# Two token chunks of a scan on four array quarters, and loads of 128 rows

## The chip, the cores and the metric

The kernel runs on one core of one Trainium2 chip. TensorE (PE in the profile) multiplies, VectorE (DVE) and ScalarE (ACT) do element-wise work and copy results out of PSUM, GpSimd (POOL) helps, and SyncE (SP) issues most transfers. Each engine works through its own instructions in order, and waits on counters that other engines raise. The metric is the device time of one execution in microseconds (us).

## The reference

A sequence of 1040 tokens (16 learned ones and 1024 of `x`, 1024 features) is normalized and goes through two layers and a last block. A layer has an attention part, a recurrent part that runs over the tokens in both directions, and a mixture of experts:

```python
x = _layer_norm(concat(meta_tokens, x), emb_ln_g, emb_ln_b)
...
def step(S, inp):                       # per head, 8 heads of 64 x 64
    r_t, w_t, k_t, v_t, kk_t, b_t = inp
    sa = jnp.einsum('bhvk,bhk->bhv', S, kk_t)
    S = S * w_t[:, :, None, :] - sa[..., None] * b_t[:, :, None, :] + v_t[..., None] * k_t[:, :, None, :]
    return S, jnp.einsum('bhvk,bhk->bhv', S, r_t)
```

The mixture of experts gives each token the gated sum of two experts' rows, which is added to the token's state and normalized again.

## The kernel before

**Tiles.** The tokens are ten tiles of C = 104, and a tile is two chunks of H = 52. Most loops run over the ten tiles.

**Embedding (0 to 66 us).** SyncE loads the constants, the first tile's x, gain and bias, three more tiles, positions and three slices of w_in; later tiles' loads wait until a buffer of four is free. For each tile VectorE takes the statistics (L313, L314, L316), ScalarE the root (L320), VectorE the affine part (L325, L328, L330); TensorE transposes the tile, ScalarE and VectorE write it as a high and a low part (hT, L536 and L522), and TensorE multiplies it by w_in.

**Scan (about 385 to 1205 us in layer 0, 2275 to 3095 in layer 1).** The recurrence is computed chunk-wise in two directions, d0 forward and d1 backward. A step handles one tile for one direction in 32 phases, which `PHASES` puts into 23 rounds; direction d1 is 11 rounds behind d0. In a round TensorE and VectorE do the phases of one direction, then a piece of attention, then those of the other direction. So a step of each direction takes a period of 23 rounds, 82.4 us; here "the d0 pass" and "the d1 pass" are the stretches in which that direction goes through phases 3 to 14.

Tiles of 128 partitions hold two heads: head 0 in rows 0 to 51 or 63, head 1 from row 64 on. A matmul of 64 rows by 52 or 64 columns uses a quarter of the array, and which quarter follows from the rows of its input and of its output. `ODD` names the two heads' rows. The phases that the change touches:

- Phase 3 turns v (`consts,u` in the profile) to token rows.
- Phase 12 and 13 multiply `kr` by `hb` (32 instructions of 104 columns each; an fp32 product is two instructions). VectorE masks the results to Ab and Ak, one instruction for each chunk (L1506).
- Phase 14 turns `hb` to token rows (`consts,hb`, 64 instructions), ScalarE copies them (hbT, L1413), and a small product `aa,rk` follows.
- Phases 16 to 25 are the levels of a triangular inverse (T, lm, XX), already on four quarters.
- Phases 26 to 31 go through the two chunks in the direction's order, three parts each: right-hand sides rh from state S and tokens, u, and outputs ys with the new S.

The results of a phase are numbered "uses" of two PSUM banks for each direction, taken in turn. `scan_free` lets a use begin when the use two before it has been read by ScalarE (`BY_ACT`) or VectorE:

```python
def scan_free(e, P, li, d, step, use):
    step, use = divmod(USES * step + use - 2, USES)
    if step >= 0:
        e.wait_ge(*P.c("scan_act" if use in BY_ACT else "scan_dve").at(li, d, step, "ev", use))
```

In phases 3 and 12 to 14 both heads of one chunk are issued, then both of the other chunk; both use rows `ODD`, so two quarters are in use.

**Combine (1893 to 1974 us in layer 0, 3825 to 3907 in layer 1).** For each tile SyncE loads two rows of expert results for each token (`ys`, 8 KB a token) and the tile's state (`h`, `t_h`); VectorE adds them (L3013, L3016), ScalarE squares them with a sum (L2890) and takes a root (L2893), VectorE does the affine part, and the next products follow.

Of the kernel before, what the change touches and what calls it, by code (L numbers as in the profile page):

```python
# [437 lines left out]
def embed_mem(P, hT):  # L438
    m = P.emb = Box()
    mark = P.top  # L440
    m.hT = hT
    m.gt, m.bt = P.region(D, "gain"), P.region(D, "bias")
    m.x = [P.region(D, "x") for _ in range(4)]
    m.tmp = [P.region(16, "stat") for _ in range(4)]
    P.top = mark


def embed_norm(P, i):
    m = P.emb
    return Norm(P, (P.c("emb_dve"), P.c("emb_act")), (0, i), m.x[i % 4], C, m.tmp[i % 4], m.gt, m.bt)  # L450
# [8 lines left out]
def embed_sp(e, P):  # L459
    m, T = P.emb, P.T  # L460

    def load(i):
        s = i % 4
        x, into = m.x[s], P.d(f"emb_x{s}_in")
        if i >= 4:
            e.wait_ge(*P.c("emb_pe").at(0, i - 4, 1))
            e.wait_ge(*P.d(f"emb_h{s}_out").at(0, i - 4))
        if i == 0:
            e.dma_start(x[0:NMETA, :], T["meta_tokens"]).then_inc(*into.tick(0, "meta"))
            e.dma_start(x[NMETA:C, :], T["x"][0, 0:C - NMETA, :]).then_inc(*into.tick(0, i))  # L470
        else:
            e.dma_start(x[0:C, :], T["x"][0, C * i - NMETA:C * (i + 1) - NMETA, :]).then_inc(*into.tick(0, i))

    load(0)
    e.dma_start(m.gt[0:C, :], rows(T["emb_ln_g"], C)).then_inc(*P.d("emb_affine_in").tick(0, "g"))
    e.dma_start(m.bt[0:C, :], rows(T["emb_ln_b"], C)).then_inc(*P.d("emb_affine_in").tick(0, "b"))
    for i in range(1, 4):
        load(i)
    positions_sp(e, P)
    for n in range(3):  # L480
        project_load(e, P, 0, n)
    for t in aged(NT, 3):
# [23 lines left out]
def embed_dve(e, P):  # L506
    m, dv, ac = P.emb, P.c("emb_dve"), P.c("emb_act")
    banks_dve(e, P)
    for t in aged(NT, 3):
        if t[0] is not None:  # L510
            e.wait_ge(*P.d(f"emb_x{t[0] % 4}_in").at(0, t[0]))
            embed_norm(P, t[0]).stats_dve(e)
        if t[1] is not None:
            if t[1] == 0:
                e.wait_ge(*P.d("emb_affine_in").end(0))
            embed_norm(P, t[1]).affine_dve(e)
        i = t[2]
        if i is not None:
            for half in range(2):
                s, src = embed_part(P, i, half)  # L520
                e.wait_ge(*ac.at(0, i, "hi", half))
                e.tensor_tensor(s.lo, src, s.hf, ALU.subtract).then_inc(*dv.tick(0, i, "lo", half))  # L522


def embed_act(e, P):
    m, ac = P.emb, P.c("emb_act")
    e.wait_ge(*P.d("consts_in").end(0))
    for r, t in enumerate(aged(NT, 3)):
        if t[0] is not None:
            embed_norm(P, t[0]).sqrt_act(e)  # L530
        i = t[2]
        if i is not None:
            for half in range(2):
                s, src = embed_part(P, i, half)
                e.wait_ge(*P.c("emb_pe").at(0, i, half))
                e.activation(s.hi, src, ACT.Copy).then_inc(*ac.tick(0, i, "hi", half))  # L536
        front_early_act(e, P, 0, r, (7, 9, 10, 11, 11))
# [711 lines left out]
def scan_free(e, P, li, d, step, use):  # L1249

    step, use = divmod(USES * step + use - 2, USES)
    if step >= 0:
        e.wait_ge(*P.c("scan_act" if use in BY_ACT else "scan_dve").at(li, d, step, "ev", use))
# [30 lines left out]
def with_state(ps, m, S, ch, row, terms):  # L1284
    mats = []
    for j in range(4):
        jc, hs = slice(64 * j, 64 * j + 64), slice(H * ch, H * ch + H)
        into = [half_rows(o) if row else crossed(ch, o) for o in range(2)]
        for (q, r), out in zip(ODD, into):
            mats.append((ps[out, jc], m.kr[q, j, row, hs], S[q, j, :], True, False))  # L1290
        for n, (x, y) in enumerate(terms):
            for (q, r), out in zip(ODD, into):
                mats.append((ps[out, jc], x[r, 4 * ch + j, row, :], y[r, jc], False, n == len(terms) - 1))
    return mats

# [10 lines left out]
def scan_pe(e, P, li, d, step, ph):  # L1306
# [11 lines left out]
    if ph == 3:  # L1318
        scan_free(e, P, li, d, step, 2)
        b = scan_bank(P, d, step, 2)  # L1320
        turns(e, P, [(b[r, 256 * ch + 64 * j:256 * ch + 64 * j + 64], rw.v[q, j, half(d, step, ch)])
                   for ch in range(2) for j in range(4) for q, r in ODD]).then_inc(*pe.tick(*key, 2))
    if 12 <= ph < 14:
        e.wait_ge(*dv.at(*key, "kr1" if ph == 12 else "hb0"))
        mat = 1 if ph == 12 else 0
        for ch in range(2):
            use = 2 * ph - 21 + ch
            b, hs = scan_bank(P, d, step, use), slice(H * ch, H * ch + H)
            scan_free(e, P, li, d, step, use)
            mms(e, [(b[r, 2 * H * j:2 * H * j + 2 * H].rearrange("p (a t) -> p a t", a=2),  # L1330
                     m.hb[q, mat, j, hs], m.kr[q, j, :, hs], True, True) for j in range(4) for q, r in ODD]
                ).then_inc(*pe.tick(*key, use))
    if ph == 14:
        for k in range(2):
            b = scan_bank(P, d, step, 7 + k)
            scan_free(e, P, li, d, step, 7 + k)
            turns(e, P, [(b[r, 256 * ch + 64 * j:256 * ch + 64 * j + 64], m.hb[q, k, j, H * ch:H * ch + H])
                       for ch in range(2) for j in range(4) for q, r in ODD]).then_inc(*pe.tick(*key, 7 + k))
# [9 lines left out]
    if 16 <= ph < 26:  # L1348
# [3 lines left out]
        places = [(4 * ch + j, ch, slice(H * j, H * j + H), half_rows(o), crossed(ch, o))  # L1352
# [19 lines left out]
    if ph >= 26:  # L1372
        x, part = divmod(ph - 26, 3)
        ch, S, use = m.chunks[x], m.S[x], 25 + 4 * x
        if part == 0:
            scan_free(e, P, li, d, step, use)
            if x == 0:
                e.wait_ge(*dv.at(*key, "T", 5))
            e.wait_ge(*(dv.at(*key, "fS", x) if step or x else dv.at(li, d, "S0")))
            if x == 0:  # L1380
                e.wait_ge(*ac.at(*key, "ev", 2))
                e.wait_ge(*dv.at(*key, "ev", 6))
            mms(e, with_state(scan_bank(P, d, step, use), m, S, ch, 0, [(m.ak, m.vt[:, ch, :])])).then_inc(
                *pe.tick(*key, use))
        if part == 1:
            b = scan_bank(P, d, step, use + 1)
            scan_free(e, P, li, d, step, use + 1)
            e.wait_ge(*ac.at(*key, "ev", use))
            mms(e, [(b[half_rows(o), 64 * j:64 * j + 64], m.TT[crossed(ch, o), 4 * ch + j, :],
                     m.rh[crossed(ch, o), 64 * j:64 * j + 64], True, True)  # L1390
                    for j in range(4) for o in range(2)]).then_inc(*pe.tick(*key, use + 1))
        if part == 2:
            b = scan_bank(P, d, step, use + 2)
            mats = []
            for j in range(4):
                jc = slice(64 * j, 64 * j + 64)
                mats += [(b[q, jc], m.tm[r, 0, ch, jc], m.vt[r, ch, jc], True, False) for q, r in ODD]
                mats += [(b[q, jc], m.tm[r, 1, ch, jc], m.uu[r, jc], False, True) for q, r in ODD]
# [3 lines left out]
            scan_free(e, P, li, d, step, use + 3)  # L1402
            mms(e, with_state(scan_bank(P, d, step, use + 3), m, S, ch, 1, [(m.ak, m.vt[:, ch, :]), (m.ab, m.uu)])
                ).then_inc(*pe.tick(*key, use + 3))


def scan_act(e, P, li, d, step, ph):
# [12 lines left out]
    if ph == 5:  # L1420
        take(m.vt[0:HP].rearrange("p c n -> p (c n)"), scan_bank(P, d, step, 2)[0:HP, :], 2)
# [11 lines left out]
    if ph == 14:  # L1433
        for k in range(2):
            take(m.tm[0:HP, k, :, :].rearrange("p c n -> p (c n)"), scan_bank(P, d, step, 7 + k)[0:HP, :], 7 + k)
# [4 lines left out]
    if ph >= 26:  # L1440
        x, part = divmod(ph - 26, 3)
        use = 25 + 4 * x
        if part == 0:
            take(m.rh[0:HP, :], scan_bank(P, d, step, use)[0:HP, 0:256], use)
        if part == 1:
            take(m.uu[0:HP, :], scan_bank(P, d, step, use + 1)[0:HP, 0:256], use + 1)
        if part == 2:
            if step and x == 0:
                e.wait_ge(*P.d(f"scan_y{d}_out").at(li, step - 1, 3))
            take(m.ys[0:HP, m.chunks[x], :], scan_bank(P, d, step, use + 3)[0:HP, 0:256], use + 3)  # L1450


def scan_dve(e, P, li, d, step, ph):
# [90 lines left out]
    if ph in (28, 31):  # L1544
# [6 lines left out]
        if x == 0:  # L1551
            e.wait_ge(*ac.at(*key, "f"))
            e.wait_ge(*dv.at(*key, "S", 0))
            shrink(1)

# [37 lines left out]
def scan_sp(e, P, li, d, step, ph):  # L1593
    if ph == 31:
        e.wait_ge(*P.c("scan_act").at(li, d, step, "ev", 32))
# [408 lines left out]
def close_head_pe(e, P, li, n):  # L2004
    rw, pe = P.rw, P.c("clo_pe")
    if n == 0:
        e.wait_ge(*P.c("scan_act").at(li, 0, NT - 1, "ev", 32))
# [819 lines left out]
NY = 3  # L2827
# [85 lines left out]

def combine_rest(e, P, li, i):
    s = combine_slot(li, i)
    e.dma_start(P.com[li].hx[s][0:C, :], P.T["h"][C * i:C * i + C, :]).then_inc(*rows_in(P, li, i).tick(li, i))
# [14 lines left out]
def combine_sp(e, P, li):  # L2931
    m, T = P.com[li], P.T

    def load_sum(i):
# [3 lines left out]
        e.dma_start(m.yv[i % NY][0:C], T["ys"][2 * C * i:2 * C * (i + 1), :].rearrange("(t k) n -> t k n", k=2)  # L2938
# [1158 lines left out]
def sync_program(e, P):  # L4097
    consts_sp(e, P)
# [189 lines left out]
```

## Time and profile before

| | us |
|---|---|
| median of three runs | 5158.15 |
| lowest and highest | 5157.1 and 5162.68 |
| the profiled execution | 5169.19 |
| its span in the trace | 5167.4 |
| TensorE busy | 4683.1 (91%) |
| VectorE busy | 3268.9 (63%) |
| ScalarE busy | 2135.3 (41%) |

The mean granted clock of TensorE in the profiled execution is 0.953 of full speed. Times in the rows count from the start of the span. A busy share is a mean over stages that are limited by different things.

### The profile page before, as it was taken

To read this page: it belongs to the slowest core of one execution; us is meant where nothing else is said; L and a number is where in the kernel's file an instruction comes from. 1 tells how busy PE (TensorE), PEld (TensorE's weight loads), DVE (VectorE), ACT (ScalarE), POOL (GpSimd) and SP (SyncE) were. 2 spreads that over 40 slices of the span, in tenths; PEclk is the share of its full clock that TensorE was granted. 3 is DMA by queue.
4 is the path that set the end of the run, shared out by engine and by line. 5 is a ranking of instruction groups with operands and counts; after the bars stand their busy time and mean duration, and the time that the engine had idled before them with its cause. 6 is when DMAs were issued, how large, how long until landed. Compare 5 with 4: busy or idle time off the path is not lost. (4 is left out here: it accounts for less than half of the span.)

```text
span 5167.4 us, 127572 instructions
## 1 busy us (share of the span) xinstructions
PE 4683.1 (91%) x56134; PEld 3993.5 (77%) x56134; DVE 3268.9 (63%) x4855; ACT 2135.3 (41%) x3915; POOL 1323.8 (26%) x952
## 2 busy tenths in 40 slices
PE   7989999989799969989998989799969988999999
PEld 6888888887588858878888887588857746788887
DVE  6336666568788874456655569788876466562662
ACT  2323333333288853433333333288854153232331
POOL 0013333332244420013333332244421100122221
PEclk9999999999899979999999999899989979999999
DMA  5420111013366664320111013367663002333333
GB/s 146 146 52 19 32 21 32 19 41 109 118 238 254 260 196 126 103 54 20 32 22 30 19 41 109 130 234 262 253 199 91 21 1 90 95 98 122 110 100 104
DMA packets 383082, 536.23 MB, mean 104 GB/s; under 512 B 136483, under 2 KB 306595, under 8 KB 354467
## 3 DMA queue, kind: packets, MB, share of 16 engines
q1 hardware_dynamic: 339714, 488.61, 29.8%
q0 software_dynamic: 41472, 34.21, 2.2%
q8 instruction: 446, 7.31, 0.6%
q10 hardware_dynamic: 1344, 5.24, 0.3%
q14 instruction: 106, 0.86, 0.1%
HBM read 573.01 MB, written 122.09 MB: 135 GB/s over the span
## 5 line engine op out<-in xcount | busy, mean ns | idle before, releaser
L282 PE MATMUL ps<-w_hi,xbT 128*128 128x512 f32 x1536 | 505.4, 400 | 17.7 <-DVE w L2743 17.7
L282 PE MATMUL ps<-hT,w_in 128*128 128x416 f32 (+1 forms) x2736 | 491.9, 338 | 4.1 <-DVE hT L3024 4.1
L282 PEld LDWEIGHTS ps<-hT,w_in 128*128 128x128 f32 x2736 | 455.6, 194 | 30.0 <-issue 19.2
L2743 DVE TENSOR_TENSOR w<-w,w_hi 128x2048 fp32r<-128x2048 f32 x192 | 430.1, 2280 | 2.2 <-ACT w_hi L2700 2.2
L1588 POOL TENSOR_TENSOR lm<-Ab,consts 116x416 f32<-116x416 f32 x240 | 253.7, 1068 | 565.9 <-PE ps L282 287.5
L2700 ACT ACTIVATE w_hi<-w 128x2048 fp32r<-128x2048 f32 x192 | 358.9, 1935 | 0.0
L282 PEld LDWEIGHTS ps<-w_hi,xbT 128*128 128x128 f32 x1536 | 291.5, 190 | 86.5 <-DVE w L2743 26.9
L282 PE MATMUL ps<-w,xbT 128*128 128x512 f32 x768 | 301.8, 393 | 0.0
L1529 DVE TENSOR_TENSOR T<-T,ps 116x832 f32<-116x832 f32 x160 | 163.1, 1020 | 214.4 <-PE ps L282 214.4
L2774 DVE TENSOR_TENSOR w<-w,w_hi 128x2048 fp32r<-128x2048 f32 x96 | 223.2, 2325 | 96.9 <-ACT w_hi L2736 96.9
L282 PE MATMUL ps<-w_hi,actT 128*128 128x512 f32 x768 | 253.5, 391 | 4.9 <-DVE actT L2769 4.9
L282 PE MATMUL ps<-v,pT 104*104 104x128 f32 x1600 | 213.2, 294 | 46.9 <-issue 46.9
L282 PE MATMUL ps<-x1T,w_gate 128*128 128x512 f32 x1056 | 248.4, 391 | 3.1 <-DVE x1T L3711 1.6
L282 PE MATMUL ps<-w_out,mixT 128*104 128x512 f32 x960 | 240.2, 404 | 10.6 <-POOL w_out L2088 5.1
L282 PE MATMUL ps<-x1T,w_up 128*128 128x512 f32 x1056 | 246.5, 389 | 0.0
L282 PE MATMUL ps<-w_down,act 128*128 128x512 f32 x1056 | 241.4, 391 | 3.0 <-POOL w_down L3937 3.0
L282 PEld LDWEIGHTS ps<-v,pT 104*104 104x104 f32 x1600 | 196.8, 184 | 54.1 <-issue 52.4
L282 PEld LDWEIGHTS ps<-x1T,w_gate 128*128 128x128 f32 x1056 | 199.3, 189 | 45.4 <-issue 1.9
L3928 POOL TENSOR_TENSOR w_up<-w_up,w_up 128x1024 fp32r<-128x1024 f32 x44 | 116.4, 2646 | 459.8 <-ACT w_up L3850 459.8
L282 PEld LDWEIGHTS ps<-w_down,act 128*128 128x128 f32 x1056 | 199.2, 189 | 44.9 <-POOL w_down L3937 3.4
L282 PEld LDWEIGHTS ps<-x1T,w_up 128*128 128x128 f32 x1056 | 198.2, 188 | 41.2
L282 PEld LDWEIGHTS ps<-w_out,mixT 128*104 128x104 f32 x960 | 159.4, 170 | 82.8 <-DVE mixT L2271 9.5
(463 smaller groups left out, 11272.3 us busy)
## 6 DMA issues: line engine op xcount, KB each, us to landing
w<-in_moe_w_dram SPq DMA_DIRECT2D x192, 1024.0 KB, 12.4
w_gate<-in_w_gate_dram SPq DMA_DIRECT2D x44, 512.0 KB, 3.8
w_up<-in_w_up_dram SPq DMA_DIRECT2D x44, 512.0 KB, 3.8
w_down<-in_w_down_dram SPq DMA_DIRECT2D x44, 512.0 KB, 3.7
w_in<-in_w_in_dram SPq DMA_DIRECT2D x36, 512.0 KB, 4.8
ys<-t_ys SPq DMA_DIRECT2D x20, 832.0 KB
t_h<-x SPq DMA_DIRECT2D x30, 416.0 KB
w_out<-in_w_out_dram SPq DMA_DIRECT2D x24, 512.0 KB, 7.9
```

Source lines behind the costliest of these rows:

```text
L282: made = e.matmul(out, a, b, start=start, stop=stop)
L1529: e.tensor_tensor(both, both, sums, ALU.add).then_inc(*dv.tick(*key, "ev", use))
L1588: e.tensor_tensor(m.LM[lv % 2][0:HP], m.ab[0:HP, :, 0, :], bc(m.lmask[0:HP, H * lv:H * lv + H].unsqueeze(1), [HP, 8, H]), ALU.mult).then_i ...
L2700: e.activation(w.hi, w.x, ACT.Copy).then_inc(*P.c("moe_act").tick(li, "w13", b, k))
L2743: e.tensor_tensor(w.lo, w.x, w.hf, ALU.subtract).then_inc(*P.c("moe_dve").tick(li, "w13", b, k))
L2774: e.tensor_tensor(w.lo, w.x, w.hf, ALU.subtract).then_inc(*dv.tick(li, "w2", b))
L3928: e.tensor_tensor(w.lo, w.x, w.hf, ALU.subtract).then_inc(*po.tick(0, c, "lo", f))
```

## The change

**Scan.** Tokens of the second chunk stand in the other head's rows (`crossed`), so that the four pairs of chunk and head use four quarters, and phases 3 and 12 to 14 issue the two chunks in turn. Both chunks' banks are therefore waited for ahead of each phase: phase 13 waits for both uses of phase 12 to be read, phase 14 for both of phase 13; uses 7 and 8 are now the two chunks and no longer the two kinds of rows. In phases 26 to 31 the second chunk's state terms and token terms lie in different rows; they go to two banks, ScalarE copies one and VectorE adds the other (for rh and for ys). `scan_taker` names who reads a use.

**Embedding.** The statistics move from VectorE to ScalarE (a sum, a mean, a sum of squares, a root). The first tile's load goes ahead of the constants, the second ahead of gain and bias. Loads of x, gain and bias have 128 rows; the rows after the 104th aren't used.

**Combine.** Loads of `ys` and `h` have 128 rows, but for the last tile.

```diff
@@ -442,12 +442,42 @@
+    m.junk = P.frt.pt[0][:, 0:D]
...
+class EarlyNorm(Norm):
...
+    def __init__(self, P, i):
+        m = P.emb
+        Norm.__init__(self, P, (P.c("emb_dve"), P.c("emb_act")), (0, i), m.x[i % 4], C, m.tmp[i % 4], m.gt, m.bt)
+        self.total, self.spread, self.junk = self.s12[:, 0:1], self.s12[:, 1:2], m.junk[0:C, :]
...
+    def stats_act(self, e):
+        e.activation(self.junk, self.x, ACT.Copy, accum_out=self.total).then_inc(*self.ac.tick(*self.key, "total"))
+        e.wait_ge(*self.ac.at(*self.key, "total"))
+        e.activation(self.mean, self.total, ACT.Copy, scale=1.0 / D).then_inc(*self.ac.tick(*self.key, "mean"))
+        e.wait_ge(*self.ac.at(*self.key, "mean"))
+        e.activation(self.junk, self.x, ACT.Square, bias=self.mean, scale=-1.0, accum_out=self.spread).then_inc(
+            *self.ac.tick(*self.key, "spread"))
+        e.wait_ge(*self.ac.at(*self.key, "spread"))
+        e.activation(self.sd, self.spread, ACT.Sqrt, bias=self.P.K["eps"][0:C, 1:2], scale=1.0 / D).then_inc(
+            *self.ac.tick(*self.key, "sd"))
...
+    def affine_dve(self, e):
+        e.wait_ge(*self.ac.at(*self.key, "spread"))
+        e.scalar_tensor_tensor(self.x, self.x, self.mean, self.gt, ALU.subtract, ALU.mult).then_inc(
+            *self.dv.tick(*self.key, "g"))
+        e.wait_ge(*self.ac.at(*self.key, "sd"))
+        e.reciprocal(self.rs, self.sd).then_inc(*self.dv.tick(*self.key, "rs"))
+        e.wait_ge(*self.dv.at(*self.key, "rs"))
+        e.scalar_tensor_tensor(self.x, self.x, self.rs, self.bt, ALU.mult, ALU.add).then_inc(
+            *self.dv.tick(*self.key, "y"))
...
-    m = P.emb
-    return Norm(P, (P.c("emb_dve"), P.c("emb_act")), (0, i), m.x[i % 4], C, m.tmp[i % 4], m.gt, m.bt)
+    return EarlyNorm(P, i)
...
@@ -467,14 +497,17 @@
-            e.dma_start(x[NMETA:C, :], T["x"][0, 0:C - NMETA, :]).then_inc(*into.tick(0, i))
+            e.dma_start(x[NMETA:128, :], T["x"][0, 0:128 - NMETA, :]).then_inc(*into.tick(0, i))
...
-            e.dma_start(x[0:C, :], T["x"][0, C * i - NMETA:C * (i + 1) - NMETA, :]).then_inc(*into.tick(0, i))
+            n = 128 if C * i - NMETA + 128 <= SEQ else C
+            e.dma_start(x[0:n, :], T["x"][0, C * i - NMETA:C * i - NMETA + n, :]).then_inc(*into.tick(0, i))
...
-    e.dma_start(m.gt[0:C, :], rows(T["emb_ln_g"], C)).then_inc(*P.d("emb_affine_in").tick(0, "g"))
-    e.dma_start(m.bt[0:C, :], rows(T["emb_ln_b"], C)).then_inc(*P.d("emb_affine_in").tick(0, "b"))
-    for i in range(1, 4):
+    consts_sp(e, P)
+    load(1)
+    e.dma_start(m.gt, rows(T["emb_ln_g"], 128)).then_inc(*P.d("emb_affine_in").tick(0, "g"))
+    e.dma_start(m.bt, rows(T["emb_ln_b"], 128)).then_inc(*P.d("emb_affine_in").tick(0, "b"))
+    for i in range(2, 4):
...
@@ -524,16 +554,19 @@
-    e.wait_ge(*P.d("consts_in").end(0))
...
-        if t[0] is not None:
-            embed_norm(P, t[0]).sqrt_act(e)
...
+        i = t[0]
+        if i is not None:
+            e.wait_ge(*P.d(f"emb_x{i % 4}_in").at(0, i))
+            if i == 0:
+                e.wait_ge(*P.d("consts_in").end(0))
+            embed_norm(P, i).stats_act(e)
...
@@ -1250,7 +1283,7 @@
-        e.wait_ge(*P.c("scan_act" if use in BY_ACT else "scan_dve").at(li, d, step, "ev", use))
+        e.wait_ge(*scan_taker(P, d, use).at(li, d, step, "ev", use))
...
@@ -1285,13 +1318,37 @@
-        into = [half_rows(o) if row else crossed(ch, o) for o in range(2)]
-        for (q, r), out in zip(ODD, into):
-            mats.append((ps[out, jc], m.kr[q, j, row, hs], S[q, j, :], True, False))
+        for q, r in ODD:
+            mats.append((ps[r, jc], m.kr[q, j, row, hs], S[q, j, :], True, False))
...
-            for (q, r), out in zip(ODD, into):
-                mats.append((ps[out, jc], x[r, 4 * ch + j, row, :], y[r, jc], False, n == len(terms) - 1))
+            for q, r in ODD:
+                mats.append((ps[r, jc], x[r, 4 * ch + j, row, :], y[r, jc], False, n == len(terms) - 1))
...
+def state_terms(ps, m, S, ch, row):
...
+    hs = slice(H * ch, H * ch + H)
+    return [(ps[r, 64 * j:64 * j + 64], m.kr[q, j, row, hs], S[q, j, :], True, True) for j in range(4) for q, r in ODD]
...
+def token_terms(ps, m, ch, row, terms):
...
+    mats = []
+    for j in range(4):
+        jc = slice(64 * j, 64 * j + 64)
+        for n, (x, y) in enumerate(terms):
+            for o in range(2):
+                c = crossed(ch, o)
+                mats.append((ps[half_rows(o), jc], x[c, 4 * ch + j, row, :], y[c, jc], n == 0,
+                             n == len(terms) - 1))
+    return mats
...
+def scan_taker(P, d, use):
...
+    summed = use >= 25 and (use - 25) % 4 in (0, 3) and P.scan[d].chunks[(use - 25) // 4]
+    return P.c("scan_act" if use in BY_ACT and not summed else "scan_dve")
...
@@ -1317,25 +1374,32 @@
-        b = scan_bank(P, d, step, 2)
-        turns(e, P, [(b[r, 256 * ch + 64 * j:256 * ch + 64 * j + 64], rw.v[q, j, half(d, step, ch)])
-                   for ch in range(2) for j in range(4) for q, r in ODD]).then_inc(*pe.tick(*key, 2))
+        e.wait_ge(*dv.at(*key, "ev", 1))
+        turns(e, P, [(P.banks[crossed(ch, o), 2 * d + ch, 64 * j:64 * j + 64], rw.v[64 * o:64 * o + 64, j, half(d, step, ch)])
+                     for j in range(4) for ch in range(2) for o in range(2)]).then_inc(*pe.tick(*key, 2))
...
+        first = 2 * ph - 21
...
-            use = 2 * ph - 21 + ch
-            b, hs = scan_bank(P, d, step, use), slice(H * ch, H * ch + H)
-            scan_free(e, P, li, d, step, use)
-            mms(e, [(b[r, 2 * H * j:2 * H * j + 2 * H].rearrange("p (a t) -> p a t", a=2),
-                     m.hb[q, mat, j, hs], m.kr[q, j, :, hs], True, True) for j in range(4) for q, r in ODD]
-                ).then_inc(*pe.tick(*key, use))
+            scan_free(e, P, li, d, step, first + ch)
+        for j in range(4):
+            for ch in range(2):
+                b, hs = scan_bank(P, d, step, first + ch), slice(H * ch, H * ch + H)
+                made = mms(e, [(b[crossed(ch, o), 2 * H * j:2 * H * j + 2 * H].rearrange("p (a t) -> p a t", a=2),
+                                m.hb[q, mat, j, hs], m.kr[q, j, :, hs], True, True) for o, (q, r) in enumerate(ODD)])
+                if j == 3:
+                    made.then_inc(*pe.tick(*key, first + ch))
...
-        for k in range(2):
-            b = scan_bank(P, d, step, 7 + k)
-            scan_free(e, P, li, d, step, 7 + k)
-            turns(e, P, [(b[r, 256 * ch + 64 * j:256 * ch + 64 * j + 64], m.hb[q, k, j, H * ch:H * ch + H])
-                       for ch in range(2) for j in range(4) for q, r in ODD]).then_inc(*pe.tick(*key, 7 + k))
+        for ch in range(2):
+            scan_free(e, P, li, d, step, 7 + ch)
+        for k, j in product(range(2), range(4)):
+            for ch in range(2):
+                b = scan_bank(P, d, step, 7 + ch)
+                made = turns(e, P, [(b[crossed(ch, o), 256 * k + 64 * j:256 * k + 64 * j + 64], m.hb[q, k, j, H * ch:H * ch + H])
+                                    for o, (q, r) in enumerate(ODD)])
+                if (k, j) == (1, 3):
+                    made.then_inc(*pe.tick(*key, 7 + ch))
...
@@ -1376,32 +1440,48 @@
-            e.wait_ge(*(dv.at(*key, "fS", x) if step or x else dv.at(li, d, "S0")))
-            if x == 0:
...
-            mms(e, with_state(scan_bank(P, d, step, use), m, S, ch, 0, [(m.ak, m.vt[:, ch, :])])).then_inc(
-                *pe.tick(*key, use))
+            b = scan_bank(P, d, step, use)
+            if ch:
+                scan_free(e, P, li, d, step, use + 1)
+                mms(e, token_terms(scan_bank(P, d, step, use + 1), m, ch, 0, [(m.ak, m.vt[:, ch, :])])
+                    ).then_inc(*pe.tick(*key, "rows", x))
+            e.wait_ge(*(dv.at(*key, "fS", x) if step or x else dv.at(li, d, "S0")))
+            if ch:
+                made = mms(e, state_terms(b, m, S, ch, 0))
+            else:
+                made = mms(e, with_state(b, m, S, ch, 0, [(m.ak, m.vt[:, ch, :])]))
+            made.then_inc(*pe.tick(*key, use))
...
-            e.wait_ge(*ac.at(*key, "ev", use))
-            mms(e, [(b[half_rows(o), 64 * j:64 * j + 64], m.TT[crossed(ch, o), 4 * ch + j, :],
-                     m.rh[crossed(ch, o), 64 * j:64 * j + 64], True, True)
+            e.wait_ge(*scan_taker(P, d, use).at(*key, "ev", use))
+            mms(e, [(b[crossed(ch, o), 64 * j:64 * j + 64], m.TT[half_rows(o), 4 * ch + j, :],
+                     m.rh[half_rows(o), 64 * j:64 * j + 64], True, True)
...
-            b = scan_bank(P, d, step, use + 2)
+            b, y = (scan_bank(P, d, step, use + n) for n in (2, 3))
...
-                mats += [(b[q, jc], m.tm[r, 0, ch, jc], m.vt[r, ch, jc], True, False) for q, r in ODD]
-                mats += [(b[q, jc], m.tm[r, 1, ch, jc], m.uu[r, jc], False, True) for q, r in ODD]
+                for k, x1 in ((0, m.vt[:, ch, :]), (1, m.uu)):
+                    mats += [(b[q, jc], m.tm[crossed(ch, o), k, ch, jc], x1[crossed(ch, o), jc], k == 0, k == 1)
+                             for o, (q, r) in enumerate(ODD)]
+            if ch:
+                scan_free(e, P, li, d, step, use + 3)
+                mms(e, state_terms(y, m, S, ch, 1)).then_inc(*pe.tick(*key, "past", x))
...
-            scan_free(e, P, li, d, step, use + 3)
-            mms(e, with_state(scan_bank(P, d, step, use + 3), m, S, ch, 1, [(m.ak, m.vt[:, ch, :]), (m.ab, m.uu)])
-                ).then_inc(*pe.tick(*key, use + 3))
+            terms = [(m.ak, m.vt[:, ch, :]), (m.ab, m.uu)]
+            if ch:
+                e.wait_ge(*ac.at(*key, "past", x))
+                made = mms(e, token_terms(y, m, ch, 1, terms))
+            else:
+                scan_free(e, P, li, d, step, use + 3)
+                made = mms(e, with_state(y, m, S, ch, 1, terms))
+            made.then_inc(*pe.tick(*key, use + 3))
...
@@ -1418,7 +1498,7 @@
-        take(m.vt[0:HP].rearrange("p c n -> p (c n)"), scan_bank(P, d, step, 2)[0:HP, :], 2)
+        take(m.vt[0:HP], P.banks[0:HP, 2 * d:2 * d + 2, 0:256], 2)
...
@@ -1441,13 +1521,23 @@
-            take(m.rh[0:HP, :], scan_bank(P, d, step, use)[0:HP, 0:256], use)
+            if m.chunks[x]:
+                e.wait_ge(*pe.at(*key, "rows", x))
+                e.activation(m.rh[0:HP, :], scan_bank(P, d, step, use + 1)[0:HP, 0:256], ACT.Copy).then_inc(
+                    *ac.tick(*key, "rows", x))
+            else:
+                take(m.rh[0:HP, :], scan_bank(P, d, step, use)[0:HP, 0:256], use)
...
+            ys = m.ys[0:HP, m.chunks[x], :]
...
-            take(m.ys[0:HP, m.chunks[x], :], scan_bank(P, d, step, use + 3)[0:HP, 0:256], use + 3)
+            if m.chunks[x]:
+                e.wait_ge(*pe.at(*key, "past", x))
+                e.activation(ys, scan_bank(P, d, step, use + 3)[0:HP, 0:256], ACT.Copy).then_inc(*ac.tick(*key, "past", x))
+            else:
+                take(ys, scan_bank(P, d, step, use + 3)[0:HP, 0:256], use + 3)
...
@@ -1552,6 +1642,13 @@
+    if ph >= 26:
+        x, part = divmod(ph - 26, 3)
+        if m.chunks[x] and part != 1:
+            use, out, name = ((25 + 4 * x, m.rh[0:HP, :], "rows") if part == 0 else (28 + 4 * x, m.ys[0:HP, 1, :], "past"))
+            e.wait_ge(*pe.at(*key, use))
+            e.wait_ge(*ac.at(*key, name, x))
+            e.tensor_tensor(out, out, scan_bank(P, d, step, use)[0:HP, 0:256], ALU.add).then_inc(*dv.tick(*key, "ev", use))
...
@@ -1592,7 +1689,8 @@
-        e.wait_ge(*P.c("scan_act").at(li, d, step, "ev", 32))
+        for use in (28, 32):
+            e.wait_ge(*scan_taker(P, d, use).at(li, d, step, "ev", use))
...
@@ -2911,9 +3009,14 @@
+def wide_rows(i):
...
+    return 128 if C * i + 128 <= L else C
...
-    s = combine_slot(li, i)
-    e.dma_start(P.com[li].hx[s][0:C, :], P.T["h"][C * i:C * i + C, :]).then_inc(*rows_in(P, li, i).tick(li, i))
+    s, n = combine_slot(li, i), wide_rows(i)
+    e.dma_start(P.com[li].hx[s][0:n, :], P.T["h"][C * i:C * i + n, :]).then_inc(*rows_in(P, li, i).tick(li, i))
...
@@ -2935,7 +3038,8 @@
-        e.dma_start(m.yv[i % NY][0:C], T["ys"][2 * C * i:2 * C * (i + 1), :].rearrange("(t k) n -> t k n", k=2)
+        n = wide_rows(i)
+        e.dma_start(m.yv[i % NY][0:n], T["ys"][2 * C * i:2 * C * i + 2 * n, :].rearrange("(t k) n -> t k n", k=2)
...
```

## Rows read from the trace of the kernel before

**Rows 1.** Stages: stretch, length, each engine's busy time, clock, DMA share, GB/s.
```profile
66.00:385.00 319.00, 300.70 (x2201) 276.35 (x2203) 121.11 (x185) 106.48 (x175) 32.77 (x19) 0.96 0.35 100
385.00:1205.00 820.00, 747.68 (x19816) 681.86 (x19805) 503.87 (x1014) 276.39 (x780) 255.87 (x233) 0.98 0.14 33
```

**Rows 2.** The same view of one scan period and of stretches of it.
```profile
647.46:729.90 82.44, 75.61 (x2020) 69.04 (x2021) 50.12 (x103) 27.52 (x78) 26.14 (x24) 0.98 0.09 20
634.76:654.87 20.11, 17.48 (x445) 15.93 (x445) 19.54 (x38) 7.14 (x20) 9.95 (x9) 1.00 0.11 23
677.60:681.00 3.40, 1.78 (x45) 1.67 (x44) 3.21 (x8) 1.69 (x4) 1.40 (x2) 1.00 0.37 75
681.00:684.40 3.40, 3.40 (x34) 3.13 (x34) 2.63 (x2) 0.00 (x0) 3.32 (x3) 0.50 0.00 0
```

**Rows 3.** Order of time, d1 pass: start, us, engine, line, operation, [idle<-releaser].
```profile
651.21 1.63 PE L282 MATMUL ps<-kr,hb 64*52 64x104 f32 x32
...
652.49 1.08 DVE L1506 TENSOR_TENSOR Ak<-ps,consts 116x416 f32<-116x416 f32 x2
...
653.12 2.00 PE L282 MATMUL ps<-consts,hb 64*52 64x64 f32 x64 [0.28 <-DVE Ak L1506]
...
654.27 0.60 ACT L1413 ACTIVATE hbT<-ps 116x512 f32<-116x512 f32 x1 [3.56 <-PE ps L282]
...
655.05 0.88 PE L282 MATMUL ps<-aa,rk 128*8 128x104 f32 x8
```

**Rows 4.** Order of time, d0 pass.
```profile
683.23 1.60 PE L282 MATMUL ps<-consts,u 64*52 64x64 f32 x30
...
686.09 1.02 DVE L1529 TENSOR_TENSOR T<-T,ps 116x832 f32<-116x832 f32 x1 [2.43 <-PE ps L282]
...
688.03 0.60 PE L282 MATMUL ps<-T,lm 52*52 52x52 f32 x32
...
691.43 1.08 DVE L1506 TENSOR_TENSOR Ab<-ps,consts 116x416 f32<-116x416 f32 x2
...
692.16 1.63 PE L282 MATMUL ps<-kr,hb 64*52 64x104 f32 x32 [0.53 <-DVE Ab L1506]
...
693.12 1.30 DVE L1506 TENSOR_TENSOR Ak<-ps,consts 116x416 f32<-116x416 f32 x2
...
695.69 0.52 PE L282 MATMUL ps<-aa,rk 128*8 128x104 f32 x4
```

**Rows 5.** Order of time, VectorE in the embedding.
```profile
30.71 0.69 DVE L313 BATCH_NORM_STATS2 stat<-x 104x6 f32<-104x512 f32 x1 [1.44 <-DMA x<-in_x_dram]
...
55.62 0.68 DVE L313 BATCH_NORM_STATS2 stat<-x 104x6 f32<-104x512 f32 x1
...
57.05 1.23 DVE L325 SCALAR_TENSOR_TENSOR x<-x,stat,gain 104x1024 f32<-104x1024 f32 x1
```

**Rows 6.** ScalarE by line, combine of layer 0: busy us, mean ns.
```profile
L2890 ACT ACTIVATE ys<-h,stat 104x1024 f32<-104x1024 f32 x10 | 11.5, 1149 | 49.6 <-DVE stat L2886 49.6
L2978 ACT ACTIVATE hT<-ps 128x416 fp32r<-128x416 f32 x20 | 9.1, 508 | 0.0
...
L2893 ACT ACTIVATE stat<-stat,consts 104x1 f32<-104x1 f32 x10 | 2.9, 294 | 0.3
L2890 ACT ACTIVATION_READ_ACCUMULATOR ys<-h,stat 104x1 f32 x10 | 1.9, 188 | 0.0
```

**Rows 7.** Order of time, VectorE in the combine stage of layer 0.
```profile
1893.80 1.28 DVE L3013 SCALAR_TENSOR_TENSOR h<-ys,gates,h 104x1024 f32<-104x1024 f32 x1 [13.77 <-DMA ys<-t_ys]
...
1919.11 1.28 DVE L3013 SCALAR_TENSOR_TENSOR h<-ys,gates,h 104x1024 f32<-104x1024 f32 x1 [1.13 <-DMA ys<-t_ys]
```

**Rows 8.** Order of time, VectorE in the combine stage of layer 1.
```profile
3839.19 1.93 DVE L325 SCALAR_TENSOR_TENSOR h<-h,stat,gain 104x1024 f32<-104x1024 f32 x1 [3.68 <-ACT ys L2890]
```

**Rows 9.** DMA from 3821 to 3833 us, loads of 104 rows among others.
```profile
DMA packets 466, 2.57 MB, mean 214 GB/s; under 512 B 47, under 2 KB 47, under 8 KB 190
```

**Rows 10.** DMA from 1183 to 1190 us, loads of 128 rows (w_out).
```profile
DMA packets 722, 2.65 MB, mean 379 GB/s; under 512 B 78, under 2 KB 78, under 8 KB 721
```

More of the change, by code:

```diff
@@ L2 @@
 from contextlib import ExitStack
-from itertools import groupby, islice
+from itertools import groupby, islice, product
 import numpy as np
@@ L509, in embed_dve @@
     for t in aged(NT, 3):
-        if t[0] is not None:
-            e.wait_ge(*P.d(f"emb_x{t[0] % 4}_in").at(0, t[0]))
-            embed_norm(P, t[0]).stats_dve(e)
         if t[1] is not None:
@@ L526, in embed_act @@
     m, ac = P.emb, P.c("emb_act")
-    e.wait_ge(*P.d("consts_in").end(0))
     for r, t in enumerate(aged(NT, 3)):
-        if t[0] is not None:
-            embed_norm(P, t[0]).sqrt_act(e)
         i = t[2]
@@ L1351, in scan_pe @@
         left, right = (both_banks(P, d, part) for part in range(2))
-        places = [(4 * ch + j, ch, slice(H * j, H * j + H), half_rows(o), crossed(ch, o))
+        places = [(4 * ch + j, ch, slice(H * j, H * j + H), crossed(ch, o), half_rows(o))
                   for j in range(4) for ch in range(2) for o in range(2)]
@@ L1433, in scan_act @@
     if ph == 14:
-        for k in range(2):
-            take(m.tm[0:HP, k, :, :].rearrange("p c n -> p (c n)"), scan_bank(P, d, step, 7 + k)[0:HP, :], 7 + k)
+        for ch in range(2):
+            take(m.tm[0:HP, :, ch, :], scan_bank(P, d, step, 7 + ch)[0:HP, :].rearrange("p (k n) -> p k n", k=2), 7 + ch)
         take(rw.bon[d][:, sl], scan_bank(P, d, step, 9)[32 * d:32 * d + 8, 0:C], 9)
@@ L2006, in close_head_pe @@
     if n == 0:
-        e.wait_ge(*P.c("scan_act").at(li, 0, NT - 1, "ev", 32))
+        e.wait_ge(*P.c("scan_dve").at(li, 0, NT - 1, "ev", 32))
         e.wait_ge(*P.c("scan_dve").at(li, 0, NT - 1, "ev", 31))
@@ L4097, in sync_program @@
 def sync_program(e, P):
-    consts_sp(e, P)
     embed_sp(e, P)
```

## Prediction

> **What bounds the kernel now.** I first read the stage table, to see how far each stage is bound by TensorE. In the scan stage of layer 0 TensorE is busy 748 of 820 us [rows 1], and the same plan runs in layer 1: the first reading is that TensorE is the bound there and that faster issue must pay. The second table, one scan period (82.44 us, 75.6 of them TensorE) and a part of it, says otherwise: from 634.76 to 654.87 VectorE is busy 19.54 of 20.11 us [rows 2]. That is the stretch in which d1 goes through phases 3 to 14. There VectorE sets the pace and TensorE's busy digits only mean that it works beside it. Third, I read both passes through phases 12 to 14 in order of time [rows 3, 4], with what each instruction waited for. The end of the scan is an alternation: a VectorE stretch at each pass, TensorE stretches between. Fourth: the embedding and the combine stage, where VectorE walks tile by tile and waits for loads [rows 5, 7, 8], and TensorE follows.
>
> The sum is against the profiled run (5169.19 us, span 5167.4), and its difference is carried over to the median of the runs shown, 5158.15, 0.2% lower. What this kernel's measurement can tell from no change is about 0.2%, 10 us.
>
> **Scan, phases 3 and 12 to 14.** Two quarters: 32 instructions of 104 columns take 1.63 us, less about 0.2 for the last one to run out, 44.7 ns each; 64 of 64 columns take 2.00 us, 28 ns each [rows 3]. Four quarters: 32 of 52 columns take 0.60 us [rows 4], 12.5 ns each; columns for columns this is half of the two-quarter pitch. So after the change 22.4 and 14.2 ns: phases 12 and 13 give 32 x 22.3 = 0.71 us each, phase 14 gives 64 x 14 = 0.89, phase 3 half of that, 0.45. Per pass 2.77 us; 40 passes (10 steps, 2 directions, 2 layers) make 111 us. That is the bound from below, if all of it were on the path.
>
> The d1 pass [rows 3]. Phase 13 ends by 652.8 before, and by 651.9 + 0.2 after. But Ak is cleared on VectorE from 652.49, behind the pT copies, in two halves of 0.54 us to 653.57; VectorE doesn't come earlier, as it is the saturated engine. Before, phase 14 began at 653.12 with the first half, since its two uses were issued one after the other (its wait was 0.28 us). After, it waits for both halves, as it takes both chunks in turn: start 653.62, 64 x 14 ns, end 654.6. Then rk: its bank is free when ACT has copied use 7, before at 654.87 (start 654.27 + 0.60), after at 654.65 + 0.1 + 0.60 = 655.35, because no use is complete before the whole phase is. rk at 655.38 against 655.05: **+0.33 us**. TensorE's queue behind it (the state terms S,kr) is late by as much.
>
> The d0 pass [rows 4]. Phase 3 (consts,u) ran at half clock, 1.60 us for 30 instructions, and VectorE was waiting for TensorE here (2.43 us, T at 686.09): half of it, 0.7 us, is a true gain. Then VectorE is dense until Ab ends at 692.51, now 691.8; phase 13 waits for both Ab where it waited for the first half (start 692.16): 691.85 + 0.72 + 0.1 = 692.7; Ak's two halves 0.59 each, to 693.9; phase 14 to 694.9; use 7 copied at 695.6; rk at 695.6 against 695.69: **-0.1 us**.
>
> **Scan, state phases.** In the period's second chunk token and state terms go apart: the same number of matmuls, plus one VectorE add of 116x256 for rh and one for ys. VectorE's idle time in a period is 82.4 less 50.1 busy [rows 2], 32 us, so two adds for each direction (half an Ak, 116x416, takes 0.54 [rows 3]; for 116x256 I take 0.4) lie beside TensorE's work if they meet no VectorE stretch; if the two that stand ahead of a TensorE wait are bare, 0.4 us per pass. ACT's copies come earlier and close gaps of 0.2 us. I take -0.3 per period.
>
> Together +0.33 - 0.1 - 0.3 = about -0.1 per period, x 20 = **-2 us**. Bounds: without the phase-3 gain and with one bare add for each direction, 0.33 + 0.6 + 0.8 = 1.7 a period, +35; from below -111.
>
> A rule of the Trainium skill speaks against this edit: "TensorEngine Tiling (Array Packing)", section "PSUM Bottleneck", says that after tiles have sped TensorE up, copying out of PSUM may become the limit. By that rule the scan term is 0, by the pitches alone it is -111. The rows of the d1 pass agree with the rule, as Ak and hbT, both copies out of PSUM, are what phase 14 and rk wait for.
>
> **Embedding.** Tiles 4 and 9 begin their statistics at 30.71 and 55.62, 4.98 us a tile; the statistics take 55.62 to 57.05, 1.43 us of it [rows 5], and go to ACT. VectorE is left with 3.55. ACT then has, by its rows in the combine stage, two passes of 1.15 + 0.19, two small ones at most 0.29 each and two hT copies at 0.51 [rows 6]: 4.28 us a tile, and ACT becomes the pace. 8 to 9 tiles x 0.7 = 6 us, and the wait of 1.44 us for tile 4 mostly goes with the wider loads, about 1; the first tile gives nothing, as ACT waits for the constants, now behind x0. The four dependent ACT steps wait for each other, which may cost 0.1 each, 4 us in all, and the bounds are -2 and -12 (VectorE's own pace, 9 x 1.43). **-7 us**, and it reaches the end, since behind 66 us TensorE is busy 301 of 319 us [rows 1].
>
> **Wide loads.** Of 104 rows: 214 GB/s over a stretch dense with ys and weight loads; of 128 rows of 4 KB: 379 GB/s [rows 9, 10]. An 832 KB ys load is 852 / 214 = 4.0 us, the 1,049 KB one 2.8: 1.2 us each. Combine of layer 0 starts with the first ys landing (1893.80) and waits 1.13 at 1919.11 [rows 7]: -1.2 and -1. Layer 1: -1.2 for the start, and of the 3.68 us at 3839.19 [rows 8] (ACT stood behind a weight load that was queued after three ys loads) 3 x 1.2 less the 1.2 already counted, -2.4. **-6 us**; bounds 0 and -9.
>
> Why width should matter is not plain from the rows. "DMA: Bandwidth & Descriptors", section "Why a DMA increments its semaphore by 16 and not by 1", of the Trainium skill says that a transfer is spread over the largest number up to 16 that divides its rows: 13 engines for 104, 16 for 128. By that rule each engine still has 8 rows, a load would take as long as before, and the sum's two load terms would be 0; the trace differs, 379 against 214 is more than 16 to 13.
>
> **Sum:** -2 - 7 - 6 = -15: **5143 us**.
>
> **Rivals.**
>
> A, the forecast: 5143, own range 5125 to 5156. 0.42, of which 0.32 faster by over 0.2% and 0.10 within.
>
> B, the other side, slower: the half clock. At 677.6 TensorE worked 1.78 of 3.40 us, behind a wait, at granted clock 1.00, and the next 3.40 us were granted 0.50, 1.2 of 2.4 GHz, with 34 instructions in all that time [rows 2]. After the change TensorE's idle time collects at phases 12 to 14: between 651.9 and 655.3 it would have 64 quarter transposes and little else, 1.3 us of work by the steps above, and as little in the d0 pass. If each pass brings one half-clock stretch, that costs half of 3.40 less the 0.5 in which TensorE waits anyway, 1.2 us; 40 of them make 48: 5143 + 48 = 5191; with one for each period 5167, so it decides from about 25 such stretches on. Against it: the faster bursts do the same columns in the same stretch, only over more of the array at once, and no row tells which of the two the clock follows. 0.30: 0.26 slower, 0.04 within. "TensorE: Matmul & The Clock Gate", section "HAM oscillation — how this bites in real kernels", of the Trainium skill tells of gaps in the work that throttle the next burst; by it the time is the 5191 above, and the row at 681.0 agrees.
>
> C, faster: TensorE is the bound after all, since VectorE's dense stretch starts earlier when TensorE's does. Half of 111: 5143 - 55 = 5088; a quarter: 5115. For it, 91% busy; against it, the 19.54 of 20.11. 0.18, faster.
>
> D: loads buy nothing (they lie behind other queue work) and ACT's chain eats the embedding gain: -2 in all, 5156. 0.10: 0.08 within, 0.02 slower.
>
> **Chances and range.** Faster 0.32 + 0.18 = 0.50; within 0.2% 0.10 + 0.04 + 0.08 = 0.22; slower 0.26 + 0.02 = 0.28. Range 5085 to 5192: it leaves out the lower part of C (0.09) and the upper of B (0.10).
>
> **What would show it.** Right: scan period 82.3 to 82.5 us; phase 14's 64 instructions in about 1.1 us, starting after a wait of over 1 us for Ak; rk waiting for ACT hbT; embedding tiles 4.3 us apart and its last affine pass near 56; first ys load landing 1.2 us sooner and the 3.68 us wait below 1.5. Wrong: a period under 81 (C), or a granted clock in the scan stage below the 0.98 of before [rows 1] with more half-clock stretches (B).

## The result and the profile after

The changed kernel takes 5217.86 us (median of three, 5204.94 to 5224.19) against 5158.15: 1.0102 times the time of before, 95% interval 1.0088 to 1.0115. It is slower, outside the forecast range, and on the side of rival B. The profiled execution is the quickest of the three (span 5203.1), so its trace shows some 36 us of the 60.

The stages, as in [rows 1]:

```profile
66.00:385.00 319.00, 296.68 (x2196) 270.94 (x2196) 116.94 (x174) 106.37 (x175) 32.80 (x19) 0.94 0.33 96
385.00:1205.00 820.00, 699.72 (x19316) 627.10 (x19313) 498.13 (x1017) 261.10 (x745) 250.02 (x229) 0.94 0.11 26
```

TensorE's work in 820 us of the scan stage fell from 748 to 700 us, and its granted clock from 0.98 to 0.94: the stage doesn't end earlier, TensorE idles more, and what it does is slower. From the first to the last rk (`aa,rk`) the scan takes 810 us in each layer; before it was 779 and 786. So in this pair of executions 56 us are lost in the scans, and some 20 come back elsewhere.

One period and three stretches of it that follow each other, as in [rows 2]:

```profile
878.26:964.30 86.04, 74.29 (x2034) 67.02 (x2035) 51.90 (x106) 27.99 (x80) 26.14 (x24) 0.93 0.09 19
955.80:959.20 3.40, 0.93 (x32) 0.76 (x33) 2.76 (x8) 1.33 (x6) 3.12 (x3) 1.00 0.09 16
959.20:962.60 3.40, 2.71 (x69) 2.37 (x70) 0.14 (x1) 1.09 (x2) 0.00 (x0) 0.50 0.02 5
962.60:966.00 3.40, 3.40 (x35) 2.71 (x37) 1.19 (x2) 0.25 (x1) 0.00 (x0) 0.50 0.00 0
```

The period grew from 82.44 to 86.04 us. In the second line TensorE works 0.93 of 3.40 us at full clock, at phase 13 of a d0 pass; the two stretches after it are granted 0.50, 1.2 GHz. This is what was seen at 677.6 [rows 2], with less work ahead and twice as long. In both layers together, TensorE ran at 0.50 for 68 us between first and last rk before, and for 215 after.

The d1 pass, as in [rows 3]:

```profile
916.25 0.93 PE L282 MATMUL ps<-kr,hb 64*52 64x104 f32 x32
917.22 1.09 DVE L1596 TENSOR_TENSOR Ak<-ps,consts 116x416 f32<-116x416 f32 x2
...
918.45 1.11 PE L282 MATMUL ps<-consts,hb 64*52 64x64 f32 x64 [1.27 <-DVE Ak L1596]
...
919.59 1.09 ACT L1493 ACTIVATE hbT<-ps 116x512 f32<-116x512 f32 x2 [4.49 <-PE ps L282]
...
920.24 0.88 PE L282 MATMUL ps<-aa,rk 128*8 128x104 f32 x8 [0.67 <-ACT hbT L1493]
```

Phase 14 waits 1.27 us where it waited 0.28, for both halves of Ak, and rk waits 0.67 for the copy of use 7, as forecast; ScalarE can begin that copy only when phase 14 is over, and makes both in a row.

The d0 pass, as in [rows 4]:

```profile
867.71 1.02 DVE L1619 TENSOR_TENSOR T<-T,ps 116x832 f32<-116x832 f32 x1 [1.93 <-PE ps L282]
...
870.85 0.93 PE L282 MATMUL ps<-kr,hb 64*52 64x104 f32 x32
...
874.28 0.93 PE L282 MATMUL ps<-kr,hb 64*52 64x104 f32 x32 [1.73 <-DVE Ab L1596]
875.24 1.09 DVE L1596 TENSOR_TENSOR Ak<-ps,consts 116x416 f32<-116x416 f32 x2 [0.61 <-PE ps L282]
...
876.47 1.11 PE L282 MATMUL ps<-consts,hb 64*52 64x64 f32 x64 [1.26 <-DVE Ak L1596]
877.61 1.08 ACT L1493 ACTIVATE hbT<-ps 116x512 f32<-116x512 f32 x2 [3.24 <-PE ps L282]
...
878.26 0.88 PE L282 MATMUL ps<-aa,rk 128*8 128x104 f32 x8 [0.67 <-ACT hbT L1493]
```

From T to rk it is 10.55 us (867.71 to 878.26); before 9.60 (686.09 to 695.69). Phase 13 waits 1.73 where it waited 0.53, phase 14 1.26 where it waited for nothing, rk 0.67. The bursts are as short as forecast: 32 instructions in 0.93, 64 in 1.11 us.

VectorE in the embedding, as in [rows 5]; L470, L473 and L475 are the affine part:

```profile
12.21 1.28 DVE L470 SCALAR_TENSOR_TENSOR x<-x,stat,gain 104x1024 f32<-104x1024 f32 x1 [6.95 <-DMA bias<-in_emb_ln_b_dram]
...
21.42 3.35 DVE L475 SCALAR_TENSOR_TENSOR x<-x,stat,bias 104x1024 f32<-104x1024 f32 x1
...
25.70 1.27 DVE L470 SCALAR_TENSOR_TENSOR x<-x,stat,gain 104x1024 f32<-104x1024 f32 x1
...
53.67 1.28 DVE L470 SCALAR_TENSOR_TENSOR x<-x,stat,gain 104x1024 f32<-104x1024 f32 x1
...
55.07 1.28 DVE L475 SCALAR_TENSOR_TENSOR x<-x,stat,bias 104x1024 f32<-104x1024 f32 x1
```

The first affine pass is at 12.21, the last begins at 55.07; tiles 3 to 9 are 4.66 us apart (25.70 to 53.67). The first passes in the two combine stages that answer to [rows 7] and [rows 8]:

```profile
1916.98 1.28 DVE L3117 SCALAR_TENSOR_TENSOR h<-ys,gates,h 104x1024 f32<-104x1024 f32 x1 [12.42 <-DMA ys<-t_ys]
```

```profile
3881.18 1.28 DVE L325 SCALAR_TENSOR_TENSOR h<-h,stat,gain 104x1024 f32<-104x1024 f32 x1 [1.31 <-ACT ys L2988]
```

The first wait fell from 13.77 to 12.42 us, and the wait of 3.68 us to 1.31.

### The profile page after: what moved, and what is told of

Same layout as the page of the kernel before. It is cut to its first block and busy times, and to the rows that moved or that the text cites. A ratio compares the mean times of both kernels' runs of the same rounds, so it can differ in the third digit from the quotient of the medians.

```text
span 5203.1 us, 127873 instructions
## 1 busy us (share of the span) xinstructions
PE 4625.1 (89%) x56134; PEld 3918.5 (75%) x56134; DVE 3290.7 (63%) x4905; ACT 2158.9 (41%) x3966; POOL 1327.8 (26%) x952
```

## The experiments

Ratios are to the kernel before, run beside each. "Half clock" is the time that the trace shows at 0.50 in stretches that begin between first and last rk, both scan stages together; "period" is the mean of both, in us.

```
kernel            median   ratio   95% interval      period  half clock
changed           5217.9   1.0102  1.0088 to 1.0115   85.6    215 us
loads_only        5148.5   0.9976  0.9966 to 0.9986   82.7     72
scan_only         5231.6   1.0134  1.0117 to 1.0152   86.5    249
chunk_by_chunk    5126.8   0.9929  0.9912 to 0.9947   81.2     85
turns_filled      5181.1   1.0039  1.0025 to 1.0053   84.2    116
turns_12_13       5161.8   1.0003  0.9990 to 1.0016   83.3    154
turns_12          5129.1   0.9947  0.9925 to 0.9968   81.5    106
chunk_3_also      5128.0   0.9939  0.9918 to 0.9960   81.2     68
chunks_filled     5115.3   0.9914  0.9894 to 0.9933   80.9      7
embedding_only    5154.1   0.9988  0.9979 to 0.9996   83.0     75
combine_only      5158.5   0.9993  0.9984 to 1.0001   82.8     75
loads_filled      5143.8   0.9967  0.9955 to 0.9978   81.9      7
```

**Which edit loses.** loads_only is the kernel before with the embedding and the combine edits of the diff (`EarlyNorm` to `embed_act`, and `wide_rows`); scan_only is the kernel before with the rest of the diff.

> The embedding and load edits alone on the scan of before. If they give what the two sums said (7 and 6 us), 5145 against 5158, a ratio of 0.9975; the trace after the change shows about 4 to 5 us from each of the embedding and the last combine stage, so 8 to 13 us is the range. If the loads and the embedding cost something elsewhere (rival), the ratio is 1.00 or above.

> The scan edit alone on the loads and the embedding of before. Theory: the whole loss is the scan's, both scan stages some 25 us longer, so about 50 us, ratio 1.010 to 1.013, more than the change as a whole. Rival: part of the loss comes from the other edits and this one is below 1.006.

0.9976 and 1.0134: the first edits gain 12 us and the scan loses 69. Together that is 57, and the change lost 53 (1.0102), which agrees within the intervals. The whole loss is the scan's.

**Which part of the scan.** chunk_by_chunk takes the turns out of phases 12 to 14 and keeps the rest:

```diff
         for ch in range(2):
             scan_free(e, P, li, d, step, first + ch)
-        for j in range(4):
-            for ch in range(2):
+            for j in range(4):
...
         for ch in range(2):
             scan_free(e, P, li, d, step, 7 + ch)
-        for k, j in product(range(2), range(4)):
-            for ch in range(2):
+            for k, j in product(range(2), range(4)):
```

> The changed kernel with phases 12 to 14 issued one chunk after the other, each chunk with its own wait, on two quarters at a time; rows, state phases and phase 3 stay as changed. Theory 1 (the turns in phases 12 to 14 are the loss, by their waits and by the half clock that follows): the scan period comes back from 86 to below 83 us, median about 5145 to 5155. Theory 2 (the split state phases with their VectorE adds are the loss): the period stays above 85 us, median above 5200.

0.9929: not only is the loss gone, the kernel is faster than loads_only by 0.5%. Theory 2, the split state phases, falls. A d0 pass of it, in order of time:

```profile
927.55 1.33 PE L282 MATMUL ps<-kr,hb 64*52 64x104 f32 x32 [1.12 <-DVE Ab L1594]
...
928.51 1.09 DVE L1594 TENSOR_TENSOR Ak<-ps,consts 116x416 f32<-116x416 f32 x2
...
929.15 1.83 PE L282 MATMUL ps<-consts,hb 64*52 64x64 f32 x64 [0.27 <-DVE Ak L1594]
...
930.30 1.32 ACT L1491 ACTIVATE hbT<-ps 116x512 f32<-116x512 f32 x2 [2.16 <-PE ps L282]
...
930.95 0.88 PE L282 MATMUL ps<-aa,rk 128*8 128x104 f32 x8
```

Phase 14 waits 0.27 for the first half of Ak, ScalarE copies use 7 beside its second half, and rk waits for nothing: 3.40 us from phase 13 to rk, 3.98 in the changed kernel and 3.53 before [rows 4]. And phase 13 takes 1.33 us where it took 1.63: the second chunk stands in other quarters and so can begin while the first runs out. That is what the crossed rows give without turns; from the start of phase 12 to rk it makes a pass without half clock 0.13 us shorter (6.33 against 6.46 for d0, 7.06 against 7.19 for d1, medians of both layers).

Next, the turns were put back in single phases: turns_12_13 has the second of the two edits above alone, turns_12 the first for phase 13 alone and the second. chunk_3_also has both and takes the turns out of phase 3 as well:

```diff
-                     for j in range(4) for ch in range(2) for o in range(2)]).then_inc(*pe.tick(*key, 2))
+                     for ch in range(2) for j in range(4) for o in range(2)]).then_inc(*pe.tick(*key, 2))
```

> The changed kernel with phase 14 alone issued one chunk after the other, phases 12 and 13 in turns. Theory: most of the 85 us between the change and chunk_by_chunk is phase 14's (its wait for the second half of Ak, rk's wait for the copy of use 7, and the half clock behind them): 5135 to 5160. Rival: phase 13's wait for both halves of Ab costs as much: 5165 to 5190.

> Turns in phase 12 alone, phases 13 and 14 by chunk. Phase 12 has no wait for a half result ahead of it, so its turns cost nothing, and VectorE's first half of Ab comes as late as the second: if the shorter burst pays, 5100 to 5122; if Ab's halves are late by it and the clock falls more often, 5130 to 5150; with no effect 5127.

> chunk_by_chunk with phase 3 by chunk too, so that no phase takes turns, and only rows, the per-chunk uses 7 and 8 and the split state phases are left of the scan edit. If phase 3's four quarters are what brought chunk_by_chunk below loads_only (0.7 us a period in the d0 pass, 14 us in all), 5138 to 5148; if the per-chunk uses or the crossed rows did it, 5125 to 5130.

From the changed kernel to turns_12_13, phase 14's turns alone, it is 51 us (1.0102 to 1.0003 of 5158); phase 13's another 29 (to 0.9947). The 5161.8 of turns_12_13 lies between its two ranges: phase 14's turns are the larger part, as the theory said, and phase 13's wait costs too, as the rival said, though not as much. Phase 12's and phase 3's turns make no difference that the intervals tell. So what makes these kernels faster than loads_only is left in chunk_3_also: the crossed rows, a use for each chunk in phase 14, or the split state phases. No run parts these three.

**Waits or clock.** turns_filled keeps the turns and every wait of the changed kernel and adds TensorE products without use into a bank's unread columns, ahead of phase 13 (8, d0 alone), of phase 14 (6) and of rk (3):

```diff
+def keep(e, P, n):
+    c = P.K["ident"][0:C, 0:C]
+    mms(e, [(P.ps[7][0:C, 128:128 + C], c, c, True, True) for _ in range(n)])
...
     if ph == 14:
+        keep(e, P, 6)
```

> The changed kernel with idle products added to TensorE (identity by identity, 104 columns, into columns of a bank that nothing reads): 8 ahead of phase 13 in d0, 6 ahead of phase 14, 3 ahead of rk. They add TensorE work and change no wait. If the half clock is most of the loss: half-clock stretches in the scan fall back from 23 a layer to 10 or fewer, and the time falls by 25 to 40 us, to about 5180. If the waits alone are the loss, the time stays at 5205 to 5220 or grows by the added work.

More work, and 32 us less time (1.0102 to 1.0039): half clock fell from 215 to 116 us, about 17 stretches a layer, not the 10 or fewer that were expected. The clock's stage line, against 0.94 above:

```profile
385.00:1205.00 820.00, 744.14 (x19948) 672.06 (x19947) 503.75 (x1032) 266.19 (x759) 250.12 (x228) 0.96 0.13 32
```

So the half clock is at least about 32 us of the loss; it is no upper bound, since the added work is itself in the way and 116 us are left. The same was tried on the best kernel, in the two long waits left: ten identity products ahead of v,pT, and the last score group ahead of the d1 pass's T,lm written twice more:

```diff
+            if n % STEPS == 1:
+                keep(e, P, 10)
...
+                if g == 2 and n % STEPS == 14:
+                    mms(e, 2 * three(out, m.qn[s].at(0), m.kn[h % 2].at(0, ts), True, True))
```

> chunk_by_chunk with added TensorE work in the two long waits that are left of a period: six more products of 208 columns (written twice over, then written for good) ahead of the d1 pass's T,lm, which waits 2.06 us for VectorE, and ten identity products ahead of v,pT, which waits 1.61 us. If half-clock stretches behind these two waits are what is left of the clock's cost (12 a layer, about 1 us each), 5100 to 5115; if the added work delays more than it saves, 5130 or above.

The stage lines of chunk_by_chunk and of chunks_filled:

```profile
385.00:1205.00 820.00, 728.30 (x19723) 653.96 (x19722) 530.71 (x1065) 283.87 (x791) 265.05 (x235) 0.97 0.15 36
```

```profile
385.00:1205.00 820.00, 738.42 (x19997) 661.84 (x19996) 539.41 (x1070) 284.11 (x792) 264.54 (x235) 1.00 0.15 36
```

The clock goes from 0.97 to 1.00, half clock to 7 us, the median from 5126.8 to 5115.3: the fastest of the study, 0.9914 of before and so faster than both kernels. Against chunk_by_chunk the intervals overlap, so a gain from the added work isn't shown here. On the scan of before:

> loads_only, with the scan of before, and the same added work as chunks_filled in the same two waits. If half-clock stretches behind these waits cost the kernel before 10 to 20 us as well, 5130 to 5140; if the added work delays as much as it saves, 5146 to 5152.

Half clock falls from 72 to 7 us there too, and the median by 5, within the intervals: where the stretches are few, taking them away is worth little, net of the added work.

**The terms of the two load edits.**

> The embedding's part alone: statistics on ScalarE, the order of its loads, x, gain and bias in 128 rows. The forecast's term is -7 us (bounds -2 and -12); the trace after the change shows the end of the embedding 4 to 5 us earlier, so 5151 to 5155 against 5158, ratio about 0.999. If the rest of loads_only's gain is not the combine's, this alone gives 0.9976.

> The combine loads of 128 rows alone. The forecast's term is -6 us (bounds 0 and -9), ratio 0.9988; the trace after the change shows about 2 us in layer 0 and 4 in layer 1. If wide loads were not faster by themselves: 1.000.

0.9988 is 6 us, clear of no change; 0.9993 is 4, not quite clear. Together 10 of loads_only's 12.

## Why the prediction was wrong

**VectorE paces the passes: right.** Four-quarter bursts came at the forecast pitch and bought no time; phase 14 waits for Ak and rk for hbT. The Trainium skill's "TensorEngine Tiling (Array Packing)", section "PSUM Bottleneck", says that copies out of PSUM may become the limit once tiles have sped up TensorE; the trace agrees, with waits of 1.27 us for Ak and 0.67 for hbT in a pass. Before, the rows had 0.28 for Ak and no wait of rk for hbT, so the prediction read a little too much into them there.

**The price of the waits: mis-sized.** The steps were +0.33 us for the d1 pass and, from T on, +0.6 for d0. From the start of phase 12 to rk, in the median of the 20 steps of both layers, d1 went from 7.19 to 7.87 us and d0 from 6.46 to 8.17, half clock included. In the passes without half clock (five of d1, three of d0) the medians are 7.64 and 7.41: +0.45 and +0.95, so 1.40 a period where the sum had 0.93. Over 20 periods that is an estimate of 28 us for the bare waits, against 19. The sum left out that both chunks now end together: Ak begins 0.96 us after phase 13 does (875.24 and 874.28), where 0.8 was counted, its two halves come in a row behind it, and both copies of hbT come after phase 14.

**Phase 3's gain of 0.7 us in the d0 pass: not there.** It was priced from a stretch at half clock (1.60 us); at full clock the burst took 1.10 us before and 0.67 after. And chunk_3_also, where phase 3 takes no turns (0.93 us), is no slower than chunk_by_chunk.

**The half clock: the step that failed.** The scan's term was -2 us and 69 were lost; the sum had nothing in it for the clock. That cost stood in rival B alone, held against the forecast with "no row tells which of the two the clock follows". The runs tell that the same columns do not keep the clock up: with as many of them in the same pass, sooner over and behind longer waits, half clock went from 72 us (loads_only) to 215, and added TensorE work without any use took it back to 116. B's count of 40 more stretches was close: (215 - 68) / 3.40 is 43. Its price of 1.2 us for each was not measured by itself; turns_filled got back 32 us for 29 of them, chunks_filled 8 us (by the ratios) for 23. Its 5191 was low in part because it stood on the forecast's base, with the waits 9 us short and phase 3's 14 us counted. The Trainium skill's "TensorE: Matmul & The Clock Gate", section "HAM oscillation — how this bites in real kernels", describes idle gaps that throttle the burst after them; the trace agrees, with 0.93 of 3.40 us of work ahead of a grant of 0.50.

**A gain that the forecast had not:** the scan edit without its turns, some 20 us (loads_only to chunk_by_chunk and chunk_3_also). The 0.13 us of each of 40 passes are 5 us of it; where the rest arises stays open. Without it the loss would have been larger still.

**Embedding -7: right in size** (-6, last affine pass near 56 as forecast), with another course: 4.66 us a tile and not 4.3, and a first affine pass at 12.21 us, not 16.67. **Combine -6:** the 1.2 us and the short wait are there, and 4 us were measured, inside the bounds. "DMA: Bandwidth & Descriptors" of the Trainium skill, section "Why a DMA increments its semaphore by 16 and not by 1", would have made this term 0; the first wait's 13.77 to 12.42 us speaks for the faster load, though combine_only's interval reaches 1.0001.

What stays open: how the 69 us of the scan edit divide between bare waits and clock, beyond the 32 us that turns_filled gave back and the estimate of 28 for the waits.

## What to carry to other kernels

Where two halves of a product are issued in turn for more of the array, the consumer's first half comes as late as its second; issue them one after the other in different quarters, and the overlap comes without the wait. A burst that is made shorter ahead of a wait on another engine gave nothing here and cost the clock of the bursts behind it, so a forecast has to count TensorE's idle time in each stretch, not only the path. If a wait can't be removed, harmless TensorE work in it may pay: it gave 32 us back where half clock was 215 us, and nothing clear of the intervals where it was 72 or 85.

## What the runs showed of the hardware

A VectorE affine pass of 104x1024 that takes 1.28 us took 3.35 at 21.42, beside this GpSimd product:

```profile
21.35 2.35 POOL L821 TENSOR_TENSOR w_in<-w_in,w_in 128x1024 fp32r<-128x1024 f32 x1 [20.90 <-ACT w_in L836]
```

Three such passes in the embedding lasted 3.18 to 3.35 us, each begun while GpSimd made a slice of w_in, and each ended 1.07 to 1.09 us after that product did, as if it had waited for it. Before, the passes of the embedding took 1.23 to 1.29 us. The earlier start brought them together with the products and cost some 6 us of VectorE's time, which may be why the tiles gained less than forecast; that wasn't tried by itself.
